# Three moves in the instruction order of GpSimd and VectorE in a state-space and long-convolution layer

## The diff under test

On GpSimd, the split of the third operand's weights (V) goes from behind `complex_parts` of round 2 to ahead of it, and the low part of the second chunk (`low_taps(ct, 1)`) goes from behind the fold of the third chunk to ahead of it, in the first iteration and in the loop. On VectorE, `sum_blocks(ct - 1, 0)` goes from behind the products of round 2 to behind the weighing of the first chunk, so ahead of the convolution of X0. No instruction is added or taken away; TensorE's and ScalarE's orders stay.

```diff
@@ GpSimd
             low_taps(0, 0)
             fold_taps(0, 1)
             split(W_AT[(1, X1)])
+            low_taps(0, 1)
             fold_taps(0, 2)
-            low_taps(0, 1)
             low_taps(0, 2)
             for ct in range(1, KT):
                 split(W_AT[(ct - 1, X0)])
                 complex_parts(ct - 1, 0)
                 complex_parts(ct - 1, 1)
+                split(W_AT[(ct, V)])
                 complex_parts(ct - 1, 2)
-                split(W_AT[(ct, V)])
                 complex_parts(ct - 1, 3)
                 fold_taps(ct, 0)
                 low_taps(ct, 0)
                 fold_taps(ct, 1)
                 split(W_AT[(ct - 1, ZH)])
+                low_taps(ct, 1)
                 fold_taps(ct, 2)
-                low_taps(ct, 1)
                 low_taps(ct, 2)
@@ VectorE
                 products(ct - 1, 2)
-                sum_blocks(ct - 1, 0)
                 convolve((ct, X1, 3))
                 products(ct - 1, 3)
                 weigh_taps(ct, 0)
+                sum_blocks(ct - 1, 0)
                 convolve((ct - 1, X0, 0))
                 fold(ct, 0)
```

## The computation

```python
def bidir_fft_conv(u, h_f, h_b, skip):
    L = u.shape[1]
    filt = jnp.concatenate([h_f, jnp.zeros((1, h_f.shape[1]), jnp.float32),
                            jnp.flip(h_b[1:], axis=0)], axis=0)
    U = jnp.fft.rfft(u.astype(jnp.float32), n=2 * L, axis=1)
    F = jnp.fft.rfft(filt, n=2 * L, axis=0)
    y = jnp.fft.irfft(U * F[None], n=2 * L, axis=1)[:, :L]
    return (y + u.astype(jnp.float32) * skip).astype(u.dtype)

def hyena_mixer(u_raw, conv_fn, conv_w, conv_b, w1, b1, w2, b2, w3, b3, w4, freq, skip):
    u = conv_fn(u_raw, conv_w, conv_b)          # 3 taps along rows of 64 tokens
    x0, x1, v = jnp.split(u, 3, axis=-1)
    h_f, h_b = hyena_filters(u.shape[1], w1, b1, w2, b2, w3, b3, w4, freq)
    return x0 * bidir_fft_conv(x1 * v, h_f, h_b, skip)
```

## Baseline

| | before |
|---|---|
| time, median of 3 runs | 1186.24 us (1170.02 to 1256.35) |
| profiled execution, time | 1187.84 us |
| profiled execution, span of the slowest core | 1186.1 us (cores 1164.3 to 1186.1) |
| PE busy | 1100.1 us, 93% |
| DVE busy | 777.0 us, 66% |
| ACT busy | 439.7 us, 37% |
| POOL busy | 330.5 us, 28% |
| mean granted clock of PE, slowest core | 0.932 |
| chain that ended last | PE 59%, DVE 21%, POOL 9% |

### Profiler output for the unedited kernel

The page is one execution under the profiler, slowest core; times in us unless marked ns, Lnnn a source line. Parts: engine busy times, 40 slices in busy tenths (PEclk is TensorE's granted clock), DMA queues, the critical chain, the costliest instruction groups (busy, mean ns, idle before and its releaser), DMA issues.

```text
span 1186.1 us, 14946 instructions; the slowest of 8 cores (1164.3 to 1186.1 us)
## 1 busy us (share of the span) xinstructions
PE 1100.1 (93%) x5520; PEld 888.8 (75%) x5520; DVE 777.0 (66%) x1304; ACT 439.7 (37%) x798; POOL 330.5 (28%) x209
## 2 busy tenths in 40 slices
PE   5699999999999999999999999899999998999897
PEld 2266888888888888877778778687787777877643
DVE  4597388668765666676775675856657667566554
ACT  4385234343342433434244243333343433424300
POOL 0101100100111101014452542715426345264220
PEclk9699788889999999999989999989899999998999
DMA  9910211112110021010010110200111101016800
GB/s 273 324 61 30 60 36 54 37 41 75 41 31 28 20 75 41 23 36 28 25 51 23 46 40 31 59 23 25 51 41 37 44 25 52 23 34 206 262 0 36
DMA packets 40216, 72.60 MB, mean 61 GB/s; under 512 B 2634, under 2 KB 25356, under 8 KB 38992
## 3 DMA queue, kind: packets, MB, share of 16 engines
q1 hardware_dynamic: 39854, 71.30, 19.6%
q10 hardware_dynamic: 290, 0.34, 0.1%
HBM read 68.75 MB, written 2.89 MB: 60 GB/s over the span
## 4 chain that ended last, share of the span: by engine, by line
PE 59%; DVE 21%; POOL 9%; issue 3%; DMA 3%; ACT 2%; SPq 1%; DVEq 0%; POOLq 0%; ACTq 0%
PE banks L140 36%; POOL buffer L639 8%; DMA buffer<-in_ada_w 3%; PE banks L804 3%; PE banks L832 2%; PE banks L1160 2%; DVE buffer L1592 2%; DVE buffer L1591 2%; DVE buffer L1977 2%; PE banks L1062 2%; PE banks L777 2%; PE banks L823 2%; POOL buffer L621 2%; PE banks L1063 2%; PE banks L1064 2%
## 5 line engine op out<-in xcount | busy, mean ns | idle before, releaser
L140 PE MATMUL banks<-buffer,buffer 128*128 128x512 f32 (+1 forms) x3024 | 676.3, 382 | 19.7 <-POOL buffer L621 19.7
L140 PEld LDWEIGHTS banks<-buffer,buffer 128*128 128x128 f32 x3024 | 545.8, 197 | 121.3 <-POOL buffer L621 21.4
L621 POOL TENSOR_TENSOR buffer<-buffer,buffer 128x1024 fp32r<-128x1024 f32 x52 | 126.3, 2428 | 530.0 <-ACT buffer L1216 528.9
L1591 DVE SCALAR_TENSOR_TENSOR buffer<-banks,buffer,buffer 128x504 f32<-128x504 f32 (+2 forms) x124 | 86.6, 699 | 252.4 <-ACT buffer L1392 139.1
L1392 ACT ACTIVATE buffer<-banks,buffer 128x512 f32<-128x512 f32 (+1 forms) x72 | 54.2, 752 | 239.7 <-PE banks L140 239.7
L639 POOL TENSOR_TENSOR buffer<-buffer 128x384 f32<-128x384 f32 (+1 forms) x80 | 105.7, 1322 | 124.4 <-DVE buffer L1942 83.3
L1279 ACT ACTIVATE buffer<-banks,buffer 128x512 f32<-128x512 f32 (+1 forms) x52 | 37.9, 728 | 209.3 <-PE banks L140 166.5
L639 POOL TENSOR_TENSOR buffer<-buffer,buffer 128x512 f32<-128x512 f32 (+2 forms) x57 | 88.7, 1556 | 70.7 <-ACT buffer L1483 65.7
L1592 DVE SCALAR_TENSOR_TENSOR buffer<-banks,buffer,buffer 128x504 f32<-128x504 f32 (+2 forms) x124 | 86.9, 701 | 4.4
L1062 PE MATMUL banks<-buffer,buffer 128*128 128x384 f32 (+1 forms) x160 | 66.1, 413 | 23.9 <-POOL buffer L639 21.2
L1450 ACT ACTIVATE buffer<-buffer,buffer 128x128 f32<-128x128 f32 x144 | 44.7, 389 | 90.8 <-DVE buffer L1924 90.7
(11 more groups left out here) (188 smaller groups left out, 1303.5 us busy)
## 6 DMA issues: line engine op xcount, KB each, us to landing
buffer<-in_w_in SPq DMA_DIRECT2D x52, 512.0 KB, 3.8
buffer<-in_x_t SPq DMA_DIRECT2D x4, 2048.0 KB, 20.6
buffer<-in_ada_w SPq DMA_DIRECT2D x8, 1024.0 KB, 23.9
buffer<-in_w_out SPq DMA_DIRECT2D x8, 1024.0 KB, 13.4
buffer<-in_filt_w SPq DMA_DIRECT2D x24, 192.0 KB, 2.6
buffer<-in_ada_w SPq DMA_DIRECT2D x8, 512.0 KB, 3.8
buffer<-in_ctx_t SPq DMA_DIRECT2D x1, 1024.0 KB, 36.2
scratch_ys<-buffer SPq DMA_DIRECT2D x8, 128.0 KB, 3.8
```

Of the source, the lines that this page charges most:

```text
L140: ins = pe.matmul(out, w[:, a, k], x[b][:, k, at:at + width], start=(k == 0 and n == 0), stop=(k == KT - 1 and n == 2))
L621: done(pool.tensor_tensor(weights(n)[:, 1], w_raw, weights(n)[:, 0].bitcast(F32), ALU.subtract), "w_split")
L1591: done(dve.scalar_tensor_tensor(a[:, :, 1:row], b[:, :, 0:row - 1], c[:, 0:1], a[:, :, 1:row], ALU.mult, ALU.add), "tap_mid")
```

## Timing with the edit

The edit saved 1.1% of the run time.

| | before | after |
|---|---|---|
| time, median of 20 runs | 1186.32 us | 1174.16 us |
| ratio after to before | | 0.989 (95% interval 0.985 to 0.993) |
| span of the slowest core, profiled execution | 1186.1 us | 1173.9 us |
| PE busy | 1100.1 us | 1089.2 us |
| DVE busy | 777.0 us | 769.5 us |

The account below looks back on a forecast made before the run. TensorE was taken to set the pace in the iterations. A gain of 40 us less 15 us lost gave 25 us, of which 23 us was taken: 1163 us, range 1142 to 1181.

Parts of the forecast that it names:

- the split's gain does not last: TensorE in the iterations: the wait for the split, 17.3 us in seven, returns one projection later, 3 to 4 us long.
- the clock loss behind that wait: Second quarter, behind TensorE's moved wait: the 1.7 us clock loss falls there, about 12 us in seven iterations.
- 3 us in seven had been allowed for this: Second quarter on TensorE: a further loss of 3 us, for those iterations where the first quarter ran fast.
- the clock regained behind the low part: TensorE's work behind the low part's wait: back at full clock, 2.7 us an iteration, 19 us in seven.
- the predicted sum of 25 us: Whole kernel: 40 us gained from the low part's move less 15 us of clock loss; 23 us was taken.
- The 21.2 us of waiting for the low part: TensorE, seven waits for the second low part: all 21.2 us go once it stands ahead of the third fold.

## Review

### Why the prediction was right, and which of its sums were off

The prediction was 1163 us within 1142 to 1181, 23 us faster; measured were 1174.2 us, 12 us faster (ratio 0.989, 0.985 to 0.993). It had the right order of events in the changed kernel, but four of its sizes were off, all of them to the kind side. The gain was half of what was forecast, and it is the width of the range, not the sum, that takes it in.

**The main cause.** In each of seven iterations TensorE had waited 2.35 us for the split of a weight tile and 2.9 to 3.3 us for the second low part of the filter, and the clock was down behind the second wait. The change turns both into one wait of 4.42 us for a bank that VectorE frees, with a slow stretch behind that one. TensorE reaches the third filter transform just when it did: 31.56 us after the iteration's first filter matmuls, against 31.41. What is gained is that nothing has to be waited for there, so the 12.85 us of work behind it run at full clock and take 10.46 us. That is 2.4 us of 77.4 an iteration, and 16.7 us from the first filter matmuls of iteration 1 to the transform back of iteration 7. Of this, 3.2 us went to a loop that began later on that core than on the one compared with it, and 2.7 us to one wait behind the loop (3.3 us before, 6.0 after); 1.4 us came back elsewhere behind the loop, and the spans differ by 12.2 us. These figures are those of the slowest core of each kernel. On the other cores the same stretch shortened by 8 to 14 us, since some of them had run the first iterations at full clock behind the same wait.

**Right: the split's gain does not last.** It was said that TensorE's wait for the split would come back one projection later, as one for a bank, 3 to 4 us long, because the sum of blocks then stands ahead of the convolution that frees the bank. It came back as 4.42 us. With the sum put back and all else as changed, the second quarter waited 0.4 us at most; the first waited 2.75 us for its own bank, and the iteration took 73.5 us in place of 75.1.

**Too small: the clock loss behind that wait.** It was taken over from the slow stretch behind the split, 1.7 us. It measured 2.5 us: the 24 matmuls took 8.13 us in place of 5.66, at a granted clock of 0.68. A longer wait was followed by a longer slow stretch, and a loss seen behind 2.35 us was not the loss behind 4.4. That is 0.8 us an iteration, 5 us in seven. The second quarter was to start about when it did before. It started 14.85 us into the iteration in place of 13.98; 3 us in seven had been allowed for this, and it was 6.

**Too large: the clock regained behind the low part,** 2.7 us an iteration by the prediction, 2.4 measured; 2 us in seven. The 2.7 us came from one iteration with a long slow stretch. Over seven iterations of that core the work behind the wait took 11.9 to 13.4 us, so one iteration was too few to price seven by.

**Left out: the wait behind the loop,** 2.7 us more. The prediction counted seven waits for a split in the iterations; its row held six of them and this one, 3.3 us, for the last gate's weights. The load of these weights is issued at the same place of the loop in both kernels, but 10.0 us passed from there to the rounding in place of 6.8. What slows it was not tested.

Together 5 + 3 + 2 + 3 = 13 us, which takes the predicted sum of 25 us to about 12, near the 12.2 us by which the spans differ.

**A term whose size was right and whose cause was not.** The 21.2 us of waiting for the low part were booked to that move. With the other two moves alone this wait fell to 7.2 us by itself, as TensorE came 3 us later, and the kernel took 1177.8 us (ratio 0.987), nearly the changed kernel's 1174.2. With the low part's move alone it took 1164.0 us (ratio 0.978), so the other two moves take back half of what this one gives. Nor were the 21.2 us saved whole there: 8.3 us came back at the same place, as a wait for VectorE's additions that free the banks.

**Not settled:** what the split's move does by itself. Beside the low part's move, with the sum in its old place, it made the iteration 0.6 us longer, 73.5 against 73.0 us; without the low part's move it was not run. Nor was it tried to load the last gate's weights earlier.

### What to carry to other kernels

Waits of one engine for several others are not a sum: ask when it would come to the second wait once the first has moved, since a later arrival takes a wait away as surely as an earlier partner does; all that it gained here was the full clock behind it, 2.3 us an iteration. Before moving an instruction on an engine that is not the bottleneck, look at what it was filling: the sum of blocks partly lay in VectorE's own wait, and its new place put it ahead of the instruction that frees TensorE's bank. Price a wait of TensorE with the slow stretch behind it, and read that stretch in all iterations and on several cores, behind waits of the same length: here the work behind one and the same wait took 10.5 us in some iterations and up to 13.4 in others.

### What the hardware showed

**The clock behind a wait.** In these iterations the granted clock stands at one of two levels, 2.4 GHz (1.00) or 1.2 GHz; windows between are mixtures. Behind 4.42 us without matmuls, the 24 matmuls of the next quarter took 8.13 us (0.68) in the changed kernel, and 7.0 to 8.4 us with the low part left in its old place; behind 1.40 us the clock stayed at 1.00. Behind the 2.35 us for the split it went both ways in one kernel: the quarter took 7.3 us in some iterations and 5.7 in others, on every core. So it did behind the wait for the low part. On core 4 of the kernel before, the matmuls behind 3.27 us of waiting ran at full clock, where core 3 ran them at 0.78 behind 2.93 us (a line of core 4's timeline, and the window that begins there):

```profile
615.03 0.44 PE L1062 MATMUL banks<-buffer,buffer 128*128 128x384 f32 x1 [3.27 <-POOL buffer L639]
...
615.03:625.58 10.55, 10.54 (x61) 9.57 (x62) 4.97 (x8) 5.13 (x8) 2.65 (x2) 1.00 0.01 2
```

So the length of a wait alone does not tell.

The distance from one matmul of 384 columns to the next was 0.32 us in the slow stretch and about 0.17 us in the fast one. The Trainium skill, "TensorE: Matmul & The Clock Gate", section "Wait — 56ns, not 53.3ns?", has start to start as the columns over 1.2 GHz at the low level and over 2.4 GHz plus about 2.5 ns at the high one: as an estimate from that page 0.320 and 0.163 us. By that rule, the trace agrees at the low level and lies 0.01 us above it at the high one.

**GpSimd and VectorE side by side.** GpSimd's subtraction of two inputs (L639, 128x512) took 1.29 us while VectorE stood idle and 2.13 us beside VectorE's sum of blocks; the sum's second addition took 1.64 us beside such shorter instructions of GpSimd and 2.77 us beside its split. In these pairs it made 0.8 and 1.1 us. The Trainium skill, "GPSIMD Engine Reference", section "1. Specifications", says that GpSimd's interfaces to the on-chip memory are shared with VectorE and that they contend when VectorE's instruction has two inputs there; these pairs of instructions agree.
